# Hybrid Conformer/S5 layer on eight cores: the output tables F of the S5 group on GpSimd, E and the chunk states at earlier steps

## The chip, the cores and the metric

The kernel runs on the eight cores of one Trainium2 chip. Every core computes 256 of the 2048 tokens, and there is no exchange between cores: each works out for itself what it needs of the others. The metric is the time of one execution in microseconds on the device, that of the slowest core.

## The reference, cut to what matters

```python
h = rms_norm(x, mix_norm_pre)
proj = h @ w_in                        # conv value | conv gate | u, 512 columns each
c = silu(layer_norm(depthwise_conv(value * sigmoid(gate), w, b)))      # width 31
# S5: 32 groups of 16 channels, 64 complex states each, both directions
a_bar = exp(lam * dt)
b_bar = ((a_bar - 1) / lam) * b
bu = einsum("blgh,gph->blgp", u, b_bar)
states = associative_scan(a * s + bu)                                  # over 2048 tokens
y = real(einsum("blgp,ghp->blgh", states, c_mat))                      # forward + backward, + d * u
z = gelu(y); z = z * sigmoid(z @ glu_w + glu_b)
x = x + rms_norm(concat([c, z]) @ w_out, post)
h = rms_norm(x, ffn_norm_pre)
x = x + rms_norm((silu(h @ w_gate) * (h @ w_up)) @ w_down, ffn_post)   # hidden width 2816
```

## The kernel before, in words

**The scan by chunks.** The tokens are cut into chunks of CH = 8, so that a state has to be known only once a chunk. Tables made of the powers of a_bar carry the rest. G (`gg_product`, line 387) is made for a quarter of the groups (8 of 32) at a time; TensorE turns it into E (`s5_matrices`, line 1351), the matrix from the inputs of a chunk to its end state, and makes the short responses from it. F (`f_part`, lines 441 to 445) is the matrix from the state ahead of a chunk to its outputs, real and imaginary part, for each quarter six tensor operations of 128x1024: a product into F, a product into the scratch tile pt, and their difference, twice. F of quarters 0 and 1 lies over G's tiles, F of quarters 2 and 3 over E's, and can be made only when these have been used. The 256 tokens of a core need the end states of all others, so `chunk_states` computes in 12 rounds the states of all chunks, eight near rounds and four far ones; ScalarE copies each round to s_sb (`evacuate_states`), and VectorE folds each unit (two near rounds or one far round) by a tree of five levels (`fold`, `step`, lines 399 to 402). `evacuate_states` of a unit waits for the fold of two units earlier.

**The stages.** TensorE first projects u of all 2048 tokens in 32 steps of 128 input channels x 512 tokens; from step 8 on as three products of high and low parts (line 1252, twelve matmuls a step). ScalarE makes the high parts (x_hi), VectorE the low ones (`low_x`, line 815, and for w `low_w`, line 823). E, the rounds and the row scales (`send_rstd`, from VectorE's `rstd_diagonals`) stand in TensorE's order behind the steps that E_AT, ROUND_AT and BC_AT name. Then come the value and gate projections of the convolution (`value_gate`, line 1414, with rounds 8 and 9 behind the third and the fourth), the convolution as 31 taps of 4 matmuls with diagonal matrices that ScalarE makes (line 1434, rounds 10 and 11 behind taps 3 and 7), the output rounds `y_round` (lines 1505 and 1507), and behind them layer norm, GELU, GLU, the output projection and the FFN, all without any part of the change.

**The order.** There are no planners: each engine runs one hand-written list. On VectorE a helper `link` counts every operation into dve_chain and waits for it, unless it is given False. `tt`, `ts`, `stt` and `cmul` wait after each operation. VectorE's list is the last part of its block: low parts, products, powers, F, folds and scans in turn; it ends with the joining of the units, the scan inside the core's own chunks (lines 1163 to 1168) and the copies to x_y, for which `y_round` waits. SP issues all transfers of x and weights in one queue; `beside` names the unit of this queue behind which it also stores u to DRAM and loads it in another layout, and each of these waits in SP's queue for its data. GpSimd makes constants at the start and the low parts of the FFN's weights (`low_part`, line 428) from 350 us on, and nothing between.

Of the kernel before, what the change touches and what calls it, by code (L numbers as in the profile page):

```python
# [16 lines left out]
F32 = mybir.dt.float32  # L17
# [22 lines left out]
E_AT = (16, 18, 20, 22)  # L40
ROUND_AT = {23: 0, 24: 1, 25: 2, 26: 3, 28: 4, 29: 5, 31: 6}
# [17 lines left out]
def hybrid_encoder(nc, t):  # L59
# [51 lines left out]
    with ExitStack() as ctx:  # L111
# [31 lines left out]
        for n, w in SMALL:  # L143
# [63 lines left out]
        g1, g2 = g12[:, 0:G * H], g12[:, G * H:2 * G * H]  # L207

# [26 lines left out]
            bc_ready bc_copied u_ready u_raw u_evac u_stored dve_chain act_chain angle_ready trig_ready scaled_done  # L235
# [55 lines left out]
        def _(sp):  # L291
# [50 lines left out]
            def load_residual():  # L342
# [6 lines left out]
                for gain, n in ((gp_mix, "mix_norm_post"), (gp_ffn, "ffn_norm_post")):  # L349
# [6 lines left out]
                      ("x", 10): (lambda: store_u(0),), ("x", 13): (lambda: store_u(1), lambda: load_u(0), lambda: load_u(1)),  # L356
# [92 lines left out]
        def _(pool):  # L449
# [13 lines left out]
            for half, d in ((slice(0, NP_), 0), (slice(NP_, P), 1)):  # L463
# [3 lines left out]
                .then_inc(s["cq_ready"], 1)  # L467
            for i in range(W_FFN, NW):
                split_lo(i)

        @block.scalar
        def _(act):
# [162 lines left out]
            evacuate_states(4)  # L635
# [140 lines left out]
        def _(v):  # L776
            made = [0]

            def link(ins, wait=True):
# [3 lines left out]
                if wait:  # L783
                    v.wait_ge(s["dve_chain"], made[0])

# [12 lines left out]
            def cmul(out_re, out_im, ar, ai, br, bi, shape):  # L798
# [3 lines left out]
                p1 = g1[:, 0:n].rearrange(pat, **sizes)  # L802
                p2 = g2[:, 0:n].rearrange(pat, **sizes)
                tt(p1, ar, br, ALU.mult)
                tt(p2, ai, bi, ALU.mult)
                tt(out_re, p1, p2, ALU.subtract)
                tt(p1, ar, bi, ALU.mult)
                tt(p2, ai, br, ALU.mult)
                tt(out_im, p1, p2, ALU.add)

            def low_x(n):
# [4 lines left out]
                                x_hi[:, n % XR, :].bitcast(F32), ALU.subtract).then_inc(x_lo_done[n % XR], 1)  # L816

            def low_w(n):
# [5 lines left out]
                                ALU.subtract).then_inc(split_done[i], 1)  # L824
# [22 lines left out]
            def discretise_1():  # L847
# [5 lines left out]
                expm1(em, pow2, xr)  # L853
                ts(kk_, th, 1.0 / (2 * math.pi), MAGIC, ALU.mult, ALU.add)
                ts(kk_, kk_, MAGIC, None, ALU.subtract)
                for part in (6.28125, 0.0019350051879882812, 3.019915981956752e-07):
                    stt(th, kk_, -part, th, ALU.mult, ALU.add)
                ts(pv[:, HALF], th, 0.5)
                link(v.tensor_scalar(pv[:, HALF], pv[:, HALF], 1.5707964, -1.5707964, ALU.min, ALU.max))
                v.sem_inc(s["angle_ready"], 1)  # L860


            def discretise_2():

                v.wait_ge(s["trig_ready"], 2)
                stt(c1, hs, -2.0, hs, ALU.mult, ALU.mult)
                stt(sn, hs, 2.0, pv[:, HCOS], ALU.mult, ALU.mult)
                tt(ar1, em, c1, ALU.mult)
                tt(ar1, ar1, em, ALU.add)
                tt(ar1, ar1, c1, ALU.add)  # L870
                stt(ai, em, 1.0, sn, ALU.add, ALU.mult)
                ts(ar, ar1, 1.0, None, ALU.add)
                low_w(0)
                tt(den, lr, lr, ALU.mult)
                tt(t1_, li, li, ALU.mult)
                tt(den, den, t1_, ALU.add)
                link(v.reciprocal(den, den))
                low_w(1)
                tt(qr, ar1, lr, ALU.mult)
                tt(t1_, ai, li, ALU.mult)  # L880
                tt(qr, qr, t1_, ALU.add)
                tt(qr, qr, den, ALU.mult)
                tt(qi, ai, lr, ALU.mult)
                tt(t1_, ar1, li, ALU.mult)
                tt(qi, qi, t1_, ALU.subtract)
                tt(qi, qi, den, ALU.mult)
                over_h = lambda a: a.unsqueeze(2).broadcast_to([P, G, H])
                low_x(KD)
                cmul(bb[:, 0], bb[:, 1], over_h(qr), over_h(qi), b_in[:, 0], b_in[:, 1], [P, G, H])
                low_w(2)  # L890
                low_x(KD + 1)

            def discretise_3():
# [11 lines left out]
                low_w(3)  # L905
                low_w(4)
                low_x(KD + 2)
# [3 lines left out]

            def powers_for_f():

                for ri in range(2):
                    link(v.tensor_copy(pf[0:NP_, ri], pw[0:NP_, ri, 1:CH + 1].rearrange("p j g -> p g j")))
                    link(v.tensor_copy(pf[NP_:P, ri], pw[NP_:P, ri, CH:0:-1].rearrange("p j g -> p g j")))
# [43 lines left out]
            def real_products(q):  # L960
# [5 lines left out]
                link(gg_product(v, q, gg(q)[:, 0], 0, 0))  # L966
                link(gg_product(v, q, p2, 1, 1))
                link(v.tensor_tensor(gg(q)[:, 0], gg(q)[:, 0], p2, ALU.subtract))
                v.sem_inc(s["gg_made"], 1)

            def imaginary_products(q):

                link(gg_product(v, q, gg(q)[:, 1], 0, 1))
                link(gg_product(v, q, pt[:], 1, 0))
# [3 lines left out]
            def output_matrices(q, ri):  # L978
# [8 lines left out]
                if ri:  # L987
                    v.sem_inc(s["f_ready"], 1)
# [689 lines left out]
```

## Time and profile before

| | |
|---|---|
| median of 3 runs | 564.01 us (561.87 to 565.19) |
| the profiled execution | 560.11 us, span of its slowest core (2) 558.3 us |
| spans of the cores | 551.6 to 558.3 us |
| TensorE, weight loads | 506.0 us (91%), 419.4 us |
| VectorE, ScalarE, GpSimd | 283.4, 264.8, 166.1 us |
| granted TensorE clock, mean | 0.956 to 0.965 of 2.4 GHz |

The profile is of the slowest core unless a core is named. Busy time is the sum of an engine's operations; what bounds a stage is read from the chain of waits, which follows the last instruction back to what released it. In a timeline each row has the start and the length in us, the line of the kernel, the operation with its output and inputs, and in brackets the idle time of the engine before it and what ended it. Rows marked x2 or more are merged neighbours. DVE is VectorE, ACT ScalarE, POOL GpSimd, PE TensorE, SPq and ACTq queues that issue transfers.

### The profile page before, as it was taken

Reading aid. Unit: us, or ns where it says so; the run is one execution under the profiler, and the core shown is the slowest. Engines: PE = TensorE matmul, PEld = TensorE weight load, DVE = VectorE, ACT = ScalarE, POOL = GpSimd, SP = SyncE. Lnnn points to the kernel's source line nnn. Section 1 sums busy time; section 2 is a strip of 40 time slices with the busy share of each in tenths; the row PEclk is TensorE's granted clock in tenths of the full one; section 3 lists DMA queues with packets and bytes.
Section 4 is the critical chain, followed back from the end, with each engine's and each line's share of the span. In section 5 each row is a group of like instructions: output and inputs, shape, how many; then the busy total and the mean of one; then the engine's idle time right before and its main releaser. Section 6 shows DMA issues by size and latency. Waiting matters only on the chain.

```text
span 558.3 us, 7978 instructions; the slowest of 8 cores (551.6 to 558.3 us)
## 1 busy us (share of the span) xinstructions
PE 506.0 (91%) x3080; PEld 419.4 (75%) x3080; DVE 283.4 (51%) x658; ACT 264.8 (47%) x496; POOL 166.1 (30%) x82
## 2 busy tenths in 40 slices
PE   6994988998979979699579999699999999999995
PEld 4453767877767768588469764599999999988884
DVE  4189959899996999999932012331121211200004
ACT  3384465788471147497226421654343433453332
POOL 1300000000000000000000000558878788899880
PEclk9997899999899989799969899799999999999999
DMA  8676473824828450220040042535555555556522
GB/s 222 219 254 221 126 251 130 230 108 133 169 74 239 127 164 21 60 69 4 0 150 1 1 168 97 188 107 188 167 190 180 190 188 177 188 204 193 199 98 75
DMA packets 48310, 80.54 MB, mean 144 GB/s; under 512 B 23872, under 2 KB 29184, under 8 KB 48144
## 3 DMA queue, kind: packets, MB, share of 16 engines
q1 hardware_dynamic: 45680, 70.33, 39.9%
q10 hardware_dynamic: 2592, 9.70, 5.3%
q8 instruction: 24, 0.39, 0.3%
q14 instruction: 14, 0.11, 0.1%
HBM read 74.22 MB, written 5.80 MB: 143 GB/s over the span
## 4 chain that ended last, share of the span: by engine, by line
PE 59%; DVE 32%; DMA 3%; ACT 3%; issue 2%; SPq 0%; DVEq 0%; ACTq 0%
PE ps L1252 38%; PE ps L1482 5%; DVE t L399 3%; DVE t L401 3%; PE ps L1507 3%; DVE t L400 3%; DVE s_sb L402 2%; DMA raw<-in_w_units 2%; PE ps L1309 2%; DVE pt L443 2%; PE ps L1414 2%; PE ps L1505 1%; DVE x_lo L815 1%; PE ps L1351 1%; DMA raw<-in_x_units 1%
## 5 line engine op out<-in xcount | busy, mean ns | idle before, releaser
L428 POOL TENSOR_TENSOR w_lo<-raw,w_hi 128x1024 fp32r<-128x1024 f32 x66 | 158.4, 2416 | 364.3 <-ACT w_hi L488 364.3
L1252 PE MATMUL ps<-t_hi,w_hi 128*128 128x256 f32 x352 | 100.0, 284 | 0.0
L1252 PE MATMUL ps<-t_hi,w_lo 128*128 128x256 f32 x352 | 99.7, 283 | 0.0
L1252 PE MATMUL ps<-t_lo,w_hi 128*128 128x256 f32 x352 | 98.8, 281 | 0.0
L488 ACT ACTIVATE w_hi<-raw 128x1024 fp32r<-128x1024 f32 x66 | 67.2, 1055 | 34.3 <-PE ps L1252 28.7
L1252 PEld LDWEIGHTS ps<-t_lo,w_hi 128*128 128x128 f32 x352 | 67.0, 190 | 0.0
L1252 PEld LDWEIGHTS ps<-t_hi,w_hi 128*128 128x128 f32 x352 | 66.1, 188 | 0.1
L1252 PEld LDWEIGHTS ps<-t_hi,w_lo 128*128 128x128 f32 x352 | 65.9, 187 | 0.0
L1233 DVE TENSOR_TENSOR act_t<-act_t,ps 128x256 f32<-128x256 f32 x22 | 9.3, 422 | 99.5 <-ACT act_t L765 99.5
L1434 PE MATMUL ps<-cin,diag 128*128 128x256 f32 x248 | 56.7, 389 | 3.3 <-DVE cin L1051 3.1
L1434 PEld LDWEIGHTS ps<-cin,diag 128*128 128x128 f32 x248 | 47.9, 195 | 11.1 <-DVE cin L1051 3.2
L1252 PE MATMUL ps<-x_hi,w_hi 128*128 128x512 f32 x96 | 41.3, 430 | 7.1 <-DVE x_lo L815 7.1
L765 ACT ACTIVATE act_t<-ps 128x256 f32<-128x256 f32 x22 | 8.4, 384 | 76.0 <-PE ps L1252 76.0
L662 ACT ACTIVATE diag<-ident,cst 128x128 f32<-128x128 f32 x124 | 37.8, 388 | 5.7 <-PE ps L1434 5.7
L1252 PE MATMUL ps<-x_hi,w_lo 128*128 128x512 f32 x96 | 39.3, 409 | 0.0
L1252 PE MATMUL ps<-x_lo,w_hi 128*128 128x512 f32 x96 | 39.3, 409 | 0.0
L1198 DVE TENSOR_SCALAR part<-ssq 128x1 f32<-128x1 f32 x4 | 0.6, 152 | 71.8 <-ACT z_ch L728 71.8
L1252 PE MATMUL ps<-w_hi,hid_hi 128*128 128x512 f32 x88 | 34.8, 395 | 0.0
L1252 PE MATMUL ps<-w_lo,hid_hi 128*128 128x512 f32 x88 | 34.8, 395 | 0.0
L1252 PE MATMUL ps<-w_hi,hid_lo 128*128 128x512 f32 x88 | 34.8, 395 | 0.0
L1309 PE MATMUL ps<-raw,w_s 128*128 128x512 f32 x64 | 30.5, 642 | 2.4 <-DMA raw<-in_x_units 2.4
L1414 PE MATMUL ps<-cols,raw 128*128 128x288 f32 x128 | 32.4, 415 | 0.0
(233 smaller groups left out, 841.0 us busy)
## 6 DMA issues: line engine op xcount, KB each, us to landing
raw<-in_w_units SPq DMA_DIRECT2D x87, 512.0 KB, 4.3
rows<-in_x_rows ACTq DMA_DIRECT2D x16, 512.0 KB, 5.0
raw<-in_x_units SPq DMA_DIRECT2D x15, 512.0 KB, 5.5
u_scratch<-u_st SPq DMA_DIRECT2D x16, 256.0 KB, 3.1
u_sb<-u_scratch SPq DMA_DIRECT2D x16, 256.0 KB, 4.4
m_in<-t_scratch SPq DMA_DIRECT2D x32, 64.0 KB, 2.3
x_cols<-in_x_columns ACTq DMA_DIRECT2D x1, 1152.0 KB, 8.3
xb<-in_x_own SPq DMA_DIRECT2D x2, 512.0 KB, 3.8
```

Source lines behind the costliest of these rows:

```text
L399: link_(engine.tensor_tensor(b1, prev, pr.broadcast_to(shape), ALU.mult), False)
L400: link_(engine.tensor_tensor(b2, prev[:, ::-1], pi.broadcast_to(shape), ALU.mult))
L401: link_(engine.tensor_tensor(b1, b1, b2, ALU.add))
L428: engine.tensor_tensor(w_lo[:, i % RING, :], raw[:, n % RAW, :], w_hi[:, i % RING, :].bitcast(F32), ALU.subtract).then_inc(split_done[i % ...
L488: act.activation(w_hi[:, i % RING, :], raw[:, n % RAW, :], ACT.Copy).then_inc(whi_done[i % RING], 1)
L662: act.activation(diag[:, k % DR, c], ident[:], ACT.Copy, scale=conv_w[:, c, k:k + 1])\
L1252: last = pe_.matmul(o, l, r, start=start and n == 0, stop=stop and n == 2)
L1309: last = pe_.matmul(ps[:, m, :], w_s[:, W_U + n // 2, u_cols(n, m)], raw[:, at, n % 2 * UB:(n % 2 + 1) * UB], start=n == 0, stop=n == KD - 1)
L1414: last = pe_.matmul(ps[:, bank, 0:CIN], w[:, k], cols[:, k, :], start=k == 0, stop=k == KD - 1)
L1434: last = pe_.matmul(ps[:, c, 0:TOK], diag[:, k % DR, c], cin[:, c, TAP0 + k:TAP0 + k + TOK], start=k == 0, stop=k == TAPS - 1)
L1482: last = pe_.matmul(ps[:, 2 * n + a, :], act_[:, k % CT, toks], raw[:, place["w", i] % RAW, a * 512:(a + 1) * 512], start=k == 0, stop=k = ...
L1507: last = pe_.matmul(o, x_y[:, ri, g, :], place_[:, ri, g0 + g % GQ, :], start=False, stop=ri == 1)
```

## The change

1. All 24 operations of F are made by GpSimd in a list of its own, each waiting for the one before. The four copies of powers that F needs (pf) go there as well. F of quarters 0 and 1 waits until all E and responses are made, that of quarters 2 and 3 for the states of rounds 8 and 9.
2. E is turned behind steps 12, 14, 16 and 18 (before: 16 to 22), and the rounds of states begin behind step 21 (before: 23), round 4 inside the steps. SP's stores and loads of u(0) and u(1) stand one x unit earlier.
3. VectorE's operations that don't depend on each other no longer wait for each other: in `step`, `cmul`, the products of G, the discretisation and the last scan, which alternates between two pairs of scratch tiles. The low parts of u's weights stand in front of or between the stages of the discretisation. A fold is one piece, where it was cut in two with low_x between; `forward_powers` stands ahead of `left_rstd`.

```diff
-E_AT = (16, 18, 20, 22)
-ROUND_AT = {23: 0, 24: 1, 25: 2, 26: 3, 28: 4, 29: 5, 31: 6}
+E_AT = (12, 14, 16, 18)
+ROUND_AT = {21: 0, 22: 1, 24: 2, 25: 3, 27: 4, 29: 5, 31: 6}
...
-                      ("x", 10): (lambda: store_u(0),), ("x", 13): (lambda: store_u(1), lambda: load_u(0), lambda: load_u(1)),
+                      ("x", 9): (lambda: store_u(0),), ("x", 12): (lambda: store_u(1), lambda: load_u(0), lambda: load_u(1)),
...
-            link_(engine.tensor_tensor(b1, prev, pr.broadcast_to(shape), ALU.mult), False)
-            link_(engine.tensor_tensor(b2, prev[:, ::-1], pi.broadcast_to(shape), ALU.mult))
-            link_(engine.tensor_tensor(b1, b1, b2, ALU.add))
-            link_(engine.tensor_tensor(o, cur, b1, ALU.add))
+            first = link_(engine.tensor_tensor(b1, prev, pr.broadcast_to(shape), ALU.mult), False)
+            link_(engine.tensor_tensor(b2, prev[:, ::-1], pi.broadcast_to(shape), ALU.mult), False)
+            engine.wait_ge(s["dve_chain"], first)
+            link_(engine.tensor_tensor(b1, b1, cur, ALU.add))
+            link_(engine.tensor_tensor(o, b1, b2, ALU.add))
...
+            def powers_for_f():
+                pool.wait_ge(s["powers_ready"], 1)
+                pool.wait_ge(s["cq_ready"], 6)
+                for ri in range(2):
+                    pool.tensor_copy(pf[0:NP_, ri], pw[0:NP_, ri, 1:CH + 1].rearrange("p j g -> p g j"))\
+                        .then_inc(s["pf_made"], 1)
...
+            def in_turn(ins):
+                done_[0] += 1
+                ins.then_inc(s["pool_chain"], 1)
+                pool.wait_ge(s["pool_chain"], done_[0])
+
+            def output_matrix(q, part):
+                if part == 0 and q == 0:
+                    pool.wait_ge(s["pf_made"], 4)
+                    pool.wait_ge(s["gg_made"], 2 * QUARTERS)
+                    pool.wait_ge(s["l_ready"], QUARTERS)
+                    pool.wait_ge(s["et_ready"], 4 * QUARTERS)
+                if part == 0 and q >= 2:
+                    pool.wait_ge(s["st_ready"], 2 * (round_of(QUARTERS + q - 2) + 1))
+                f_part(pool, in_turn, q, part, pt[:])
+                if part == 5:
+                    pool.sem_inc(s["f_ready"], 1)
+
+            powers_for_f()
+            for q in range(QUARTERS):
+                for part in range(6):
+                    output_matrix(q, part)
             for i in range(W_FFN, NW):
                 split_lo(i)
...
-            evacuate_states(4)
             evacuate_states(5)
```

VectorE's list from the second quarter on, after the change (before, `powers_for_f` and `output_matrices(0, 0)` stood around doubled_powers and chunk_powers, `output_matrices(0, 1)` behind low_x(30), folds 0 to 2 were cut in two with low_x(27), (29) and (31) between, and the other `output_matrices` stood around folds 5 to 7):

```diff
+            doubled_powers(range(0, LEVELS + 1))
             low_x(23)
+            chunk_powers()
             low_x(24)
+            v.wait_ge(s["pf_made"], 4)
             low_x(25)
+            fold(0)
             low_x(26)
             rstd_diagonals(3)
             low_x(27)
+            fold(1)
+            low_x(28)
             scale_u(2)
             low_x(29)
             add_d()
             low_x(30)
+            fold(2)
             low_x(31)
+            forward_powers()
             left_rstd()
             normalise_columns()
             scale_u(3)
             gate_conv(0)
             fold(3)
             gate_conv(1)
             scan_runs(range(1, RUN // 2))
             gate_conv(2)
             fold(4)
             gate_conv(3)
             scan_runs(range(RUN // 2, RUN))
-            output_matrices(1, 0)
             fold(5)
-            output_matrices(1, 1)
-            output_matrices(2, 0)
-            output_matrices(2, 1)
             fold(6)
-            output_matrices(3, 0)
-            output_matrices(3, 1)
             fold(7)
```

## Rows read from the trace of the kernel before

**Rows 1.** The page: busy us, share of the span and instructions of each engine.

```profile
PE 506.0 (91%) x3080; PEld 419.4 (75%) x3080; DVE 283.4 (51%) x658; ACT 264.8 (47%) x496; POOL 166.1 (30%) x82
```

**Rows 2.** The chain of waits: start us, us, what; a projection step, the last copies.

```profile
94.18 2.80 PE ps L1252 x12
...
281.67 0.77 DVE x_y L1172 x2
```

**Rows 3.** Timeline of TensorE: start us, us, line, operation, count, idle before and releaser.

```profile
140.55 0.54 PE L1252 MATMUL ps<-x_hi,w_hi 128*128 128x512 f32 x1 [2.50 <-DVE x_lo L815]
...
166.34 24.36 PE L1414 MATMUL ps<-cols,raw 128*128 128x288 f32 x96
...
190.63 2.09 PE L1365 MATMUL ps<-u_sb,ef 128*64 128x64 f32 x64
...
205.79 8.81 PE L1434 MATMUL ps<-cin,diag 128*128 128x256 f32 x32 [3.11 <-DVE cin L1051]
...
232.67 40.41 PE L1434 MATMUL ps<-cin,diag 128*128 128x256 f32 x184
...
282.46 0.60 PE L1505 MATMUL ps<-m_sb,u_own 128*32 128x128 f32 x2 [9.38 <-DVE x_y L1172]
...
282.85 1.06 PE L1507 MATMUL ps<-f_sb,x_y 128*32 128x128 f32 x4
...
292.48 0.60 PE L1507 MATMUL ps<-f_sb,x_y 128*32 128x128 f32 x4
```

**Rows 4.** Groups by form: count, busy us, mean ns; the scratch product of F.

```profile
L443 DVE TENSOR_TENSOR pt<-pf,cc 128x1024 f32<-128x1024 f32 x8 | 9.8, 1225 | 0.3
```

**Rows 5.** Timeline of VectorE, columns of rows 3.

```profile
108.64 0.19 DVE L787 TENSOR_TENSOR g<-qr_t 128x32 f32<-128x32 f32 x1
...
127.25 0.96 DVE L399 TENSOR_TENSOR t<-s_sb,qr_t 128x768 f32<-128x768 f32 x1
...
128.12 0.95 DVE L400 TENSOR_TENSOR t<-s_sb,qi_t 128x768 f32<-128x768 f32 x1
...
129.11 0.96 DVE L401 TENSOR_TENSOR t<-t 128x768 f32<-128x768 f32 x1
...
155.70 0.69 DVE L815 TENSOR_TENSOR x_lo<-raw,x_hi 128x512 fp32r<-128x512 f32 x1
...
175.66 0.46 DVE L1051 TENSOR_TENSOR cin<-ps,sig 128x288 f32<-128x288 f32 x1 [3.82 <-ACT sig L646]
...
197.46 0.68 DVE L399 TENSOR_TENSOR t<-s_sb,qr_f 128x512 f32<-128x512 f32 x1
```

**Rows 6.** Timelines of GpSimd and VectorE around the first x_diag.

```profile
352.83 2.35 POOL L428 TENSOR_TENSOR w_lo<-raw,w_hi 128x1024 fp32r<-128x1024 f32 x1 [0.24 <-ACT w_hi L488]
...
354.35 0.91 DVE L1221 TENSOR_SCALAR x_diag<-ident,rstd 128x128 f32<-128x128 f32 x1
...
359.78 0.29 DVE L1221 TENSOR_SCALAR x_diag<-ident,rstd 128x128 f32<-128x128 f32 x1
```

**Rows 7.** A stretch: busy us and count per engine, granted clock, DMA share, GB/s.

```profile
141.00:144.20 3.20, 3.20 (x9) 2.53 (x8) 3.13 (x4) 0.00 (x0) 0.00 (x0) 0.50 0.97 253
```

**Rows 8.** Timelines of GpSimd and VectorE on core 4, at 14 us.

```profile
14.37 1.49 POOL L461 TENSOR_SCALAR cc<-cc 128x512 f32<-128x512 f32 x1 [10.96 <-DMA dd<-in_s_d]
...
14.00 1.02 DVE L796 SCALAR_TENSOR_TENSOR pv<-pv 128x32 f32<-128x32 f32 x3
...
15.06 0.18 DVE L791 TENSOR_SCALAR pv<-pv 128x32 f32<-128x32 f32 x1
...
15.28 0.62 DVE L859 TENSOR_SCALAR pv<-pv 128x32 f32<-128x32 f32 x1
```

**Rows 9.** VectorE on core 2: the same three operations.

```profile
15.73 0.65 DVE L796 SCALAR_TENSOR_TENSOR pv<-pv 128x32 f32<-128x32 f32 x3
```

**Rows 10.** GpSimd's low parts, ns min/median/max: beside VectorE, then beside nothing.

```profile
L428 POOL TENSOR_TENSOR w_lo<-raw,w_hi x1: 2472/2472/2472, 371.3 to 371.3; 128x1024 fp32r<-128x1024 f32 x1
...
L428 POOL TENSOR_TENSOR w_lo<-raw,w_hi x3: 2401/2402/2408, 494.7 to 499.5; 128x1024 fp32r<-128x1024 f32 x3
```

More of the change, by code:

```diff
@@ L207, in hybrid_encoder, with scratch_of @@
         g1, g2 = g12[:, 0:G * H], g12[:, G * H:2 * G * H]
+        beside_g12 = pt[:].rearrange("p g h j -> p (g h j)")
+        def scratch_of(n):
+            if 4 * n <= 2 * G * H:
+                return [g12[:, i * n:(i + 1) * n] for i in range(4)]
+            return [a[:, i * n:(i + 1) * n] for a in (g12, beside_g12) for i in range(2)]
         gg_even, bb, pe, s_sb, z_tok = over(
@@ L852, in discretise_1 @@
                 tt(th, li, dt_, ALU.mult)
[L853 to L858, printed above, removed]
+                kr, r, pol = pv[:, 20], pv[:, 21], pv[:, 22]
+                stt_ahead = lambda o, a, s1, b: link(v.scalar_tensor_tensor(
+                    out=o, in0=a, scalar=s1, in1=b, op0=ALU.mult, op1=ALU.add), False)
@@ new lines, in discretise_1 @@
+                n = link(v.scalar_tensor_tensor(out=pol, in0=pol, scalar=1.0 / 24, in1=r, op0=ALU.add, op1=ALU.mult), False)
+                v.wait_ge(s["dve_chain"], m)
+                link(v.tensor_copy(pow2, pvi[:].bitcast(F32)), False)
+                v.wait_ge(s["dve_chain"], n)
+                for c in (1.0 / 6, 0.5, 1.0):
+                    stt(pol, pol, c, r, ALU.add, ALU.mult)
+                tt(pol, pol, pow2, ALU.mult)
+                stt(em, pow2, -1.0, pol, ALU.add, ALU.add)
@@ new lines, in discretise_2 @@
+                v.wait_ge(s["dve_chain"], sine)
+                link(v.scalar_tensor_tensor(out=ai, in0=em, scalar=1.0, in1=sn, op0=ALU.add, op1=ALU.mult), False)
+                v.wait_ge(s["dve_chain"], product)
+                product = tt_ahead(ar1, ar1, em, ALU.add)
+                v.wait_ge(s["dve_chain"], squares)
+                squares = tt_ahead(den, den, t1_, ALU.add)
+                v.wait_ge(s["dve_chain"], product)
+                tt_ahead(ar1, ar1, c1, ALU.add)
+                v.wait_ge(s["dve_chain"], made[0])
@@ L910, in discretise_3 @@
                     link(v.tensor_copy(pe[NP_:P, ri], pw[NP_:P, ri, 0:CH].rearrange("p j g -> p g j")))
[L912 to L916, printed above, removed]
+                v.sem_inc(s["powers_ready"], 1)
             def doubled_powers(levels):
@@ L1059, in _ @@
             v.wait_ge(s["consts_in"], 48)
+            low_w(0)
+            low_w(1)
             discretise_2()
+            low_x(8)
+            low_w(2)
+            low_x(9)
             discretise_3()
+            low_w(3)
+            low_w(4)
+            low_x(10)
             low_w(5)
@@ L1115, in _ @@
             scale_u(3)
-            fold(2, range(LEVELS - 3, -1, -1))
             gate_conv(0)
@@ L1120, in _ @@
             scan_runs(range(1, RUN // 2))
-            forward_powers()
             gate_conv(2)
@@ L1157, in _ @@
             shape = [P, 2, G, RUN - 1]
[L1158 to L1168 removed]
+            n = 2 * G * (RUN - 1)
@@ L1169, in _ @@
+            v.wait_ge(s["dve_chain"], made[0])
             v.sem_inc(s["scanned"], 1)
```

199 lines of the change are left out of this document (116 added, 83 removed).

## The prediction, made before the changed kernel had run

> **What bounds the kernel now.** I read the page first. VectorE is busy for 283 of 558 us and GpSimd only for 166 [rows 1], nearly all of it after 350 us, where it makes the low parts of the FFN's weights. Then the chain of waits: up to about 45 us it mixes transfers, ScalarE and VectorE, then it is VectorE's up to 75 us, TensorE's from 88 to 123 us, and VectorE's again until the scan's last copy [rows 2]. What comes after is TensorE's own and moves as one piece.
>
> The timeline of TensorE shows what a shorter VectorE chain can give back. The gate projections start at 166.34, the far rounds of states at 190.63, the convolution at 205.79 after 3.11 us for the last gate_conv, and its last part ends at 232.67 + 40.41 = 273.1 [rows 3]. Only then does TensorE stand idle, 9.38 us, for VectorE's copies of the scan. So whatever VectorE saves, the output rounds can't start before the convolution ends, and that follows from its start: 273.1 - 205.8 = 67.3 us, set by TensorE's taps, ScalarE's diagonals and the loads between them, none of which the change touches.
>
> **The change with free engines.** First I work out the schedule as if GpSimd and VectorE never met.
>
> F leaves VectorE: 24 operations of 1.225 us (eight stand in the row, the other sixteen are alike) [rows 4], 30 us with the gaps, of which about 23 stand behind 205 us. Operations that no longer wait for the one before start 0.87 us apart instead of 0.99 (at 128x768) [rows 5], so each wait that is removed saves 0.12 us: about 1 us a quarter of products and 0.6 us a fold. Two low parts of weights (0.6 us each) move into VectorE's wait for the sines. Together that brings the first rstd_diagonals from 52 to 48 us.
>
> E turned from step 12 then runs as TensorE reaches it: with 2.8 us a step [rows 2] and some 3 us a quarter of E, step 12 ends at about 61 and the last quarter at 90.5 us (112 before), and VectorE reaches doubled_powers at 91 instead of 108.6 [rows 5]. SP's queue is moved too: the four stores of u(0) and u(1) and the loads behind them stand one x unit earlier, and the x units behind them wait for scale_u. Round 0 waits about 1 us for its u, at 102 us; I cost the rest at nothing, because x units 13 to 15 still land before their steps.
>
> Two waits are new. VectorE waits for pf_made ahead of low_x(25), but GpSimd's four copies can start at 44 us and are 50 us early. GpSimd waits for E and for rounds 8 and 9, and behind F in its queue are only the low parts of the FFN's weights, of which the first runs at 350 us today (the second stands in the rows at 352.83) [rows 6]; F ends 100 us earlier even at twice its price.
>
> But fold(0) needs the states of round 1, at 112.5 us, so VectorE, out of work at 102.6, loses 10 us. Then low_x(28) stands behind all of fold(1) (125.7 to 134.6), and TensorE waits 4.8 us for it; low_x(31) stands behind all of fold(2), whose states come at 147.7: 147.7 + 8.9 + 0.6 = 157.2, where it started at 155.70 before [rows 5]. A wait of 2.5 us already put a step at the lower clock (1.2 GHz, 0.50 of full, behind 140.55) [rows 3, 7], so I let step 31 run at half speed. The gate projections then start at 168.2, 2 us later than before, and the 20 us that E gained are gone.
>
> From there on: VectorE still waits for the first gate (3.82 us before, 8 to 10 now) [rows 5], the last gate_conv is ready before ScalarE's first diagonals, and the convolution starts at 206.8, 1 us later; its end is 274.1. VectorE, without 23 us of F, without forward_powers (4 us, done in the wait) and with some 5 us of removed waits, has scanned by 260, 14 us ahead. So TensorE goes on at once: 282.46 - 274.1 = 8.4 us gained. And the first two output rounds run without the idle time before them at the full clock, where their four matmuls take 0.60 us and not 1.06 [rows 3]: 5.1 us of rounds become 2.6, another 2.5. **Free engines: -10.9 us.**
>
> **What two engines do to each other.** This is the point at which I don't take the -10.9. In the kernel before, GpSimd and VectorE hardly ever work at the same time, but where they do, the trace shows that they exclude each other:
> - x_diag, a TENSOR_SCALAR of 128x128, takes 0.29 us alone and 0.91 us beside GpSimd: it starts 1.5 us into GpSimd's 2.35 us (352.83 to 355.18) and ends at 355.26, 0.08 us after it [rows 6].
> - On core 4 three SCALAR_TENSOR_TENSORs with two inputs in SBUF take 1.02 us where GpSimd's operation starts beside the third, and 0.65 us alone [rows 8, 9]. So it isn't one kind of VectorE operation only. The next one passes in 0.18 us, 0.7 us into GpSimd's 1.49, and the one behind it is held again, 0.62 us against 0.18, until GpSimd ends at 15.86.
> - GpSimd's operation that starts on the heels of a two-input VectorE operation takes 2.472 us instead of 2.40 [rows 10].
>
> F on GpSimd is 24 operations of 128x1024, the shape of w_lo: 2.40 us each [rows 10], 58 us, all with inputs in SBUF. Bounds: below, 1.2 us of VectorE lost for each (half of the operation is open to VectorE, as the gap on core 4 hints); above, 2.9 us (twice the 1.49 us of the 128x512 operation, if broadcast inputs are as slow [rows 8]). I take 2.40, since the nearest row, x_diag, shows no opening in the second half. VectorE's own turns come in between, about two small operations for one of GpSimd's.
>
> *First half.* F(0) and F(1), 12 operations, may start when E is turned, at 90.5 us, and VectorE is then at the thirty small operations of doubled_powers; low_x(23), which TensorE needs at 109, stands behind them. 12 x 2.40 = 28.8 us. Of these the 10 us in which VectorE would have waited for the states of round 1 are no loss, nor some 3 us in later waits: +16 us at the gate projections, with the bounds +4 (12 x 1.2 = 14.4, less 10) and +22 (12 x 2.9 = 34.8, less 13).
>
> *Second half.* F(2) waits for round 8 and F(3) for round 9, so 12 more operations start at the end of round 8 (190.63 + 2.09 in the kernel before [rows 3], 194.7 in the free schedule) and run without a pause beside fold(4), 20 operations and 6.9 us long, which stands ahead of the last gate_conv (its first one at 197.46) [rows 5]. Free of GpSimd the convolution would start 206.8 - 194.7 = 12.1 us behind round 8. With two VectorE operations for one of GpSimd's, ten of GpSimd's fall ahead of it: 10 x 2.40 + 6.9 of fold + 0.5 of the gate = 31.4 us, so +19. Bounds: three for one, seven of them, 16.8 + 7.4 = 24.2, +12 (ten at 1.2 us: 19.4, +7); one for one, all twelve, 28.8 + 7.4 = 36.2, +24 (at 2.9 us 42.2, +30). What GpSimd still holds up behind gate_conv(3) lies in the 14 us that VectorE is ahead.
>
> The sum: -10.9 + 16 + 19 = +24 us on the profiled execution's 560.1, 584. The median of the runs is 564.0, 3.9 us more, so I predict **588 us**.
>
> The Trainium skill, "SBUF — State Buffer", section "Who interferes with whom", says the same more strictly: a VectorE instruction with two SBUF inputs and a GpSimd instruction that reads SBUF exclude each other, and the one behind is blocked for the whole of the other instruction. The traces agree in the blocking; on core 4 they show an opening in the middle. By the page alone, one for one, the sum would be -10.9 + 16 + 24 = +29, 593 us.
>
> **The rivals.**
> - *F hides (faster).* GpSimd gets its turn only where VectorE waits anyway, or VectorE's 1024-wide inputs pass it. For it: GpSimd has 300 idle us, F is needed only after 282 us, and the openings of core 4. Against it stand x_diag and core 4 [rows 6, 8]. It gives -10.9: 553 us. It decides where less than about 1.2 us is lost for each operation of F, since the 10 us of waits in the first half then take most of it.
> - *Half the price (no change).* 1.2 us for each: -10.9 + 4 + 7 = 0, 564 us.
> - *The broadcast operations are slow and the turns are one for one*: -10.9 + 22 + 30 = +41, 605 us.
> - In all of these E's early turning brings nothing by itself. Were its 20 us kept up to the gate projections, each would be lower by up to the 14 us by which VectorE is ahead of the convolution; against that stand low_x(28) and low_x(31), each behind a whole fold.
>
> **How the numbers follow.** Exclusion at about the full price, 0.75, range 572 to 606 (from three for one to slow broadcasts one for one); half the price, 0.12; F hides, 0.13. A measurement can tell some 0.5% (2.8 us) from no change. Slower: 0.75 and a share of the half-price case, 0.78; same 0.07; faster 0.15. The range takes in the half-price case and the near side of the hidden one, 555 to 606.
>
> **What would show it.** In the profile after: GpSimd's F from about 91 us, each 2.4 us or longer; VectorE's small operations of doubled_powers, 0.19 us now, stretched to over 2 us, one in two or three; TensorE waiting over 10 us for low_x(23); the fold ahead of the last gate_conv over 20 us long where it took 7; the convolution starting at 235 to 250; no idle time between its end and the output rounds, and these at 0.60 us. I am wrong if VectorE's operations keep their lengths beside F (then 553), or if GpSimd's are stretched instead. If the convolution starts at 207 and the rounds still wait, the scan is later than I think.

## The result

The changed kernel takes 582.3 us (median of 4 runs, 581.8 to 594.8) against 564.6 us (4 runs of the kernel before on the same chip): 1.031 times the time before, 95% interval 1.025 to 1.037. In some runs, as that of 594.8 us, the cores of one die are granted a lower clock and end later: the ratios and intervals here leave such runs out, the medians take in every run. It is slower by about 18 us, where 24 were predicted: 588 us, with 582.3 in the range of 555 to 606. The profiled execution took 581.8 us; its slowest core is core 0 (in the profile before it was core 2).

The page after, the row that answers to [rows 1]:

```profile
PE 507.5 (88%) x3080; PEld 420.9 (73%) x3080; DVE 283.9 (49%) x630; ACT 264.6 (46%) x496; POOL 222.4 (38%) x110
```

GpSimd has 56 us more. But VectorE, which gave away 29 us of F, is as busy as before (283.9 us, 283.4 before). A busy time that stays when work leaves is waiting that the profile books as work. Without F at all (e1 below) VectorE is busy for 240.5 us, so 43 us of the 283.9 are waiting inside its own operations.

From the turned E on, the two engines now work at the same time. Timelines of GpSimd and VectorE after (core 0), merged by start (columns of [rows 3]; an operation of VectorE in doubled_powers was 0.19 us before [rows 5]):

```profile
91.24 2.05 POOL L449 TENSOR_TENSOR f_sb<-pf,cc 128x1024 f32<-128x1024 f32 x1 [43.12 <-PE ps L1452]
...
95.47 2.69 POOL L453 TENSOR_TENSOR f_sb<-f_sb,pt 128x1024 f32<-128x1024 f32 x1
...
95.86 2.34 DVE L1011 COPY qr_t<-pw 128x32 f32<-128x32 f32 x1
...
100.31 1.99 POOL L451 TENSOR_TENSOR pt<-pf,cc 128x1024 f32<-128x1024 f32 x1
...
100.41 1.94 DVE L834 TENSOR_TENSOR g<-qi_t,qr_t 128x32 f32<-128x32 f32 x1
...
102.27 0.18 DVE L834 TENSOR_TENSOR qr_t<-g 128x32 f32<-128x32 f32 x1
...
102.38 2.42 POOL L453 TENSOR_TENSOR f_sb<-f_sb,pt 128x1024 f32<-128x1024 f32 x1
...
102.38 0.19 DVE L837 TENSOR_TENSOR qi_t<-g 128x32 f32<-128x32 f32 x1
...
102.61 2.24 DVE L834 TENSOR_TENSOR g<-qr_t 128x32 f32<-128x32 f32 x1
...
104.77 0.18 DVE L834 TENSOR_TENSOR g<-qi_t 128x32 f32<-128x32 f32 x1
```

Follow the ends. The operation of 100.41 ends at 102.35, 0.05 us behind GpSimd's (102.30). Then two operations of VectorE pass at 0.18, issued before or just as GpSimd's next one begins, and the third, issued 0.2 us after GpSimd has begun, ends at 104.85, with GpSimd's end at 104.80. So one operation of VectorE lasts as long as one of GpSimd's, and one to three small ones slip through where GpSimd goes from one operation to the next. In both stretches with F, on all eight cores, every operation of VectorE that is issued 0.1 us or more into one of GpSimd's is held to that one's end.

The second half, VectorE's fold(4) after and the gate behind it. The same 20 operations took 7.3 us on this core before; the first two rows are the first and the last of them there, the others are of the kernel after:

```profile
195.62 0.68 DVE L399 TENSOR_TENSOR t<-s_sb,qr_f 128x512 f32<-128x512 f32 x1
...
202.76 0.19 DVE L402 TENSOR_TENSOR far<-s_sb,t 128x32 f32<-128x32 f32 x1
...
209.46 1.87 DVE L406 TENSOR_TENSOR t<-s_sb,qr_f 128x512 f32<-128x512 f32 x1 [0.50 <-ACT s_sb L610]
...
213.62 2.84 DVE L409 TENSOR_TENSOR t<-t,s_sb 128x512 f32<-128x512 f32 x1
...
225.56 2.06 DVE L410 TENSOR_TENSOR s_sb<-t 128x256 f32<-128x256 f32 x1
...
229.88 0.28 DVE L407 TENSOR_TENSOR t<-s_sb,qi_f 128x128 f32<-128x128 f32 x1
...
237.52 0.19 DVE L410 TENSOR_TENSOR far<-t 128x32 f32<-128x32 f32 x1
...
237.85 0.46 DVE L1128 TENSOR_TENSOR cin<-ps,sig 128x288 f32<-128x288 f32 x1
```

The fold takes 28.3 us. Twelve of its first thirteen operations are held, one by each of GpSimd's twelve (208.84 to 236.42); only the one at 229.88 slips through, issued 0.01 us before GpSimd's next begins. The last seven run at their own length, when GpSimd is done.

What TensorE makes of it. Its timeline after answers to [rows 3]:

```profile
120.03 0.79 PE L1353 MATMUL ps<-x_hi,w_hi 128*128 128x512 f32 x1 [9.23 <-DVE x_lo L866]
...
148.98 0.79 PE L1353 MATMUL ps<-x_hi,w_hi 128*128 128x512 f32 x1 [4.78 <-DVE x_lo L866]
...
171.56 0.79 PE L1353 MATMUL ps<-x_hi,w_hi 128*128 128x512 f32 x1 [10.14 <-DVE x_lo L866]
...
206.66 2.09 PE L1466 MATMUL ps<-u_sb,ef 128*64 128x64 f32 x64
...
238.37 9.00 PE L1535 MATMUL ps<-cin,diag 128*128 128x256 f32 x32 [19.65 <-DVE cin L1128]
...
305.69 0.41 PE L1606 MATMUL ps<-m_sb,u_own 128*32 128x128 f32 x2
...
305.93 0.60 PE L1608 MATMUL ps<-f_sb,x_y 128*32 128x128 f32 x4
```

The last wait of 9.38 us [rows 3] is gone, and the rounds run at 0.60 us from the first; in its place stand 9.23, 4.78, 10.14 and 19.65 us. The windows of the two stretches with F on GpSimd: start and end, length, then busy us and count of PE, PEld, DVE, ACT and POOL, the granted clock, the DMA share and GB/s:

```profile
91.00:118.20 27.20, 17.85 (x87) 12.83 (x85) 27.02 (x31) 15.80 (x32) 25.85 (x12) 0.89 0.60 188
208.80:236.40 27.60, 9.92 (x96) 7.82 (x96) 26.90 (x14) 6.99 (x20) 26.60 (x12) 0.73 0.34 96
```

VectorE is "busy" for all 27 us, with only 31 and 14 operations in them. Twelve operations of GpSimd take 26.8 and 27.6 us, 2.23 and 2.30 us each with the gap.

### The profile page after: what moved, and what is told of

It is laid out like the page before. It is cut to its first block, busy times and chain, and to the rows that moved or that the text cites. A ratio compares the mean times of both kernels' runs of the same rounds, so it can differ in the third digit from the quotient of the medians.

```text
span 580.0 us, 7967 instructions; the slowest of 8 cores (569.4 to 580.0 us)
## 1 busy us (share of the span) xinstructions
PE 507.5 (88%) x3080; PEld 420.9 (73%) x3080; DVE 283.9 (49%) x630; ACT 264.6 (46%) x496; POOL 222.4 (38%) x110
## 4 chain that ended last, share of the span: by engine, by line
PE 65%; DVE 23%; DMA 4%; ACT 4%; issue 2%; SPq 1%; DVEq 0%; ACTq 0%
PE ps L1353 36%; PE ps L1535 9%; PE ps L1583 4%; PE ps L1515 4%; DVE g L834 3%; DMA raw<-in_w_units 2%; PE ps L1608 2%; DVE t L406 2%; DVE x_lo L866 2%; DVE t L409 2%; DVE s_sb L410 2%; DVE t L407 2%; PE ps L1410 2%; PE ps L1466 1%; DMA raw<-in_x_units 1%
## 5 line engine op out<-in xcount | busy, mean ns | idle before, releaser
L1353 PE MATMUL ps<-t_lo,w_hi 128*128 128x256 f32 x352 | 99.4, 282 | 0.0
L534 ACT ACTIVATE w_hi<-raw 128x1024 fp32r<-128x1024 f32 x66 | 67.1, 1053 | 34.4 <-PE ps L1353 25.2
L1353 PE MATMUL ps<-x_hi,w_hi 128*128 128x512 f32 x96 | 43.9, 458 | 28.2 <-DVE x_lo L866 25.0
L1353 PEld LDWEIGHTS ps<-x_hi,w_hi 128*128 128x128 f32 x96 | 20.3, 212 | 35.2 <-DVE x_lo L866 25.0
L449 POOL TENSOR_TENSOR ef<-pf,cc 128x1024 f32<-128x1024 f32 x4 | 8.3, 2067 | 91.1 <-PE ps L1466 90.8
L1353 PE MATMUL ps<-x_lo,w_hi 128*128 128x512 f32 x96 | 41.6, 434 | 0.0
L1353 PE MATMUL ps<-x_hi,w_lo 128*128 128x512 f32 x96 | 41.4, 431 | 0.0
```

What stands on the lines that cost most here:

```text
L534: act.activation(w_hi[:, i % RING, :], raw[:, n % RAW, :], ACT.Copy).then_inc(whi_done[i % RING], 1)
L1353: last = pe_.matmul(o, l, r, start=start and n == 0, stop=stop and n == 2)
```

## Where the time went, by stages

Single cores mislead here, since the cores of one run stand up to 6 us apart at the first states before and 8 to 12 us in the changed kernel and its variants. So this table takes, from TensorE's timeline of each of the 8 cores, the first instruction of each stage, and gives the median over the cores of each stage's length, in us. "States" is round 0, "gate" the gate projections, "conv" the convolution, "output" the first output round, "mean" the row for the convolution's mean (L1525 before, L1626 after). The runs e1 to e11 are told below.

| kernel | to states | states to gate | gate to conv | conv to output | output to mean |
|---|---|---|---|---|---|
| before | 112.9 | 50.2 | 38.6 | 76.6 | 7.9 |
| changed | 98.2 | 80.2 | 55.1 | 67.1 | 5.4 |
| e1, no F | 98.0 | 67.9 | 37.4 | 67.3 | 5.4 |
| e2, F(0), F(1) | 98.0 | 80.7 | 37.4 | 67.3 | 5.4 |
| e3, F(2), F(3) | 99.7 | 68.9 | 55.6 | 67.3 | 5.4 |
| e4, memsets | 102.7 | 69.6 | 37.7 | 67.3 | 5.4 |
| e5, F on VectorE | 99.4 | 68.6 | 37.4 | 67.4 | 5.4 |
| e6, low parts first | 100.8 | 56.8 | 40.1 | 65.6 | 5.4 |
| e7, before with F moved | 114.6 | 68.6 | 59.9 | 68.8 | 5.4 |
| e8, F halved | 102.2 | 78.6 | 46.0 | 68.8 | 5.4 |
| e9, columns first | 100.4 | 49.1 | 38.3 | 67.4 | 5.4 |
| e10, e9 with late E | 126.9 | 50.8 | 38.1 | 67.2 | 5.4 |
| e11, e9 with F on GpSimd | 99.3 | 60.7 | 56.4 | 67.6 | 5.4 |

## The experiments

**e1, e2, e3: F taken off GpSimd, wholly and by halves.**

```diff
-                f_part(pool, in_turn, q, part, pt[:])
+                if q == 0 and part == 0:
+                    in_turn(pool.memset(f_sb[:], 0.0))
```

e2 has `if q < 2:` ahead of f_part and no memset, e3 the memset and `if q >= 2:`.

> The changed kernel without the 24 operations of F on GpSimd (one memset fills f_sb in their place, so F is left out of the result; all waits and semaphores stay). Theory (free engines -10.9 us, and the rest is exclusion): 553 us, gate projections at about 168, convolution at about 207, no idle time before the output rounds. Rival (the new order, low_x behind whole folds and the two new waits, is what costs the time): still 575 to 582, gate projections at 180 or later.

> Only F(0) and F(1) are computed, on GpSimd beside doubled_powers; F(2) and F(3) are left out of the result. Theory: 553 + 15 = 568 us, gate projections at 183 as in the changed kernel, convolution about 15 us later than without F, at 222. Rival (VectorE is 10 us early in the first half and hides it): 553 to 556, gate projections at 168 to 171.

> Only F(2) and F(3) are computed, on GpSimd from the end of round 8 on; F(0) and F(1) are left out of the result (one memset fills them). Theory: 553 + 17 = 570 us, gate projections at 168, convolution about 30 us behind round 8, at 223 to 225. Rival (the wait for the diagonals or the 14 us by which the scan is ahead hide it): 553 to 558.

Measured: e1 555.7 us, 0.988 of before (interval 0.981 to 0.995); e2 564.3, 1.001 (0.999 to 1.004); e3 574.8, 1.020 (1.013 to 1.027). I had 553, 568 and 570. The operations of F alone turn a kernel that is 1.2% faster into one that is 3.1% slower, so the rival that blamed the new order for the loss has fallen. In the table the first half costs 80.7 - 67.9 = 12.8 us between states and gate, the second 55.6 - 37.4 = 18.2 us between gate and conv, and the changed kernel shows both, 12.3 and 17.7. The total times add up less evenly (+8.6 and +19.2 over e1), since the slowest core decides: in e1 the output starts at 278.8 us on the slowest core and at 270 on the median one, in e2 at 286.6 and 284.

The windows over the same two stretches in e1, to be laid beside those above. In the first, VectorE is busy for 13.3 us, half of it, with twice the operations, and TensorE runs at full clock. The third row is VectorE's wait for the states ahead of fold(0), which GpSimd's first dozen fills in the changed kernel; the last is the convolution's start, which now waits for ScalarE's diagonals.

```profile
91.00:118.00 27.00, 24.43 (x128) 18.94 (x125) 13.32 (x62) 19.73 (x39) 3.53 (x1) 1.00 0.79 239
208.80:236.40 27.60, 20.80 (x186) 17.43 (x182) 21.39 (x55) 15.89 (x46) 0.00 (x0) 0.88 0.27 73
...
114.96 0.96 DVE L406 TENSOR_TENSOR t<-s_sb,qr_t 128x768 f32<-128x768 f32 x1 [10.66 <-ACT sw L629]
...
211.26 8.84 PE L1536 MATMUL ps<-cin,diag 128*128 128x256 f32 x32 [1.97 <-ACT diag L708]
```

**e4: memsets in F's place.**

```diff
-                f_part(pool, in_turn, q, part, pt[:])
+                o = f_at[q][0][:, part // 3, f_at[q][1]:f_at[q][1] + GQ, :]
+                in_turn(pool.memset(pt[:] if part % 3 == 1 else o, 0.0))
```

> GpSimd's 24 operations of F become 24 memsets of the same 128x1024 at the same places and in the same chain: it writes as much and reads nothing (F is left out of the result). Theory (what excludes VectorE is that GpSimd reads SBUF): VectorE's operations keep their 0.18 to 0.7 us, 553 to 556 us. Rival (GpSimd's writing holds VectorE as well): the operations of doubled_powers are stretched beside each memset, and the time lies between 565 and 582 by the length of a memset.

Measured: 559.2 us in the median of four runs (555.7, 557.8, 560.5 and 607.6), against 562.9 for the kernel before beside them. That is a little above the 553 to 556 I gave and 3.5 us above e1, where the changed kernel is 27 above. By stages the memsets cost 1.7 and 0.3 us over e1 where F costs 12.3 and 17.7, though GpSimd is working in the same places. The timelines of e4, GpSimd's and VectorE's, and behind them two rows of its core 7:

```profile
91.60 0.99 POOL L507 MEMSET f_sb<- 128x1024 f32 x1 [44.28 <-PE ps L1453]
...
92.64 0.95 POOL L507 MEMSET pt<- 128x1024 f32 x1
...
93.66 1.97 POOL L507 MEMSET f_sb<- 128x1024 f32 x2
...
91.58 1.04 DVE L1012 COPY qr_t<-pw 128x32 f32<-128x32 f32 x1
...
92.66 0.97 DVE L1013 COPY qi_t<-pw 128x32 f32<-128x32 f32 x1
...
93.67 0.19 DVE L835 TENSOR_TENSOR g<-qr_t 128x32 f32<-128x32 f32 x1
...
93.88 0.18 DVE L835 TENSOR_TENSOR g<-qr_t,qi_t 128x32 f32<-128x32 f32 x1
...
92.84 1.96 POOL L507 MEMSET f_sb<- 128x1024 f32 x2
...
92.78 1.13 DVE L842 TENSOR_SCALAR qi_t<-qi_t 128x192 f32<-128x192 f32 x1
```

The thirty TENSOR_TENSORs of doubled_powers keep their 0.18 us beside the memsets: GpSimd at work doesn't hold them, GpSimd reading SBUF does. But a COPY that meets a memset is held to its end (0.97 to 1.04 us for 128x32), and so is a TENSOR_SCALAR (1.13 us for 128x192 on core 7, 0.26 for the same operation of the changed kernel when F(1) is done). So there are two kinds of exclusion, and a few operations that read one tensor are what the memsets hold. The Trainium skill, "SBUF — State Buffer", section "Who interferes with whom", says just this: a VectorE instruction with two SBUF inputs contends with a GpSimd instruction that reads SBUF and not with one that only writes it, and a copy or a TENSOR_SCALAR can enter a mode that takes the whole shared pair of ports. e4 agrees in which operations are held; the mode itself no run here shows.

**e8: F's operations cut in two.**

```diff
-                f_part(pool, in_turn, q, part, pt[:])
+                for half in range(2):
+                    f_part(pool, in_turn, q, part, pt[:], half)
```

f_part then takes 4 of a quarter's 8 groups, 128x512, at a time.

> The changed kernel with each of GpSimd's operations of F cut into two of 128x512, 48 instead of 24, the same work. Theory (the engines take turns by whole operations, one for one, so a small VectorE operation waits for the length of one GpSimd operation): the 20 operations of fold(4) wait for some 20 operations of 1.1 to 1.2 us, so the fold takes 22 to 26 us and not 28; 575 to 580 us. Rival (GpSimd holds the port until its queue of F is empty, or VectorE's share is one of time): 581 to 585, the same as the changed kernel.

Measured: 573.4 us, 1.021 of before (1.017 to 1.026), below the 575 to 580 I gave. That is 9 us less than the changed kernel by the medians and some 6 by the ratios, though GpSimd does 7 us more (229.8 us on the page). fold(4) takes 19.2 us, from 209.58 to 228.79, and not 28.3, less than the 22 to 26 I gave; the wait for the last gate_conv falls from 19.65 to 10.62. VectorE's and TensorE's rows of e8:

```profile
213.55 1.44 DVE L410 TENSOR_TENSOR s_sb<-t 128x512 f32<-128x512 f32 x1
...
225.12 0.21 DVE L407 TENSOR_TENSOR t<-s_sb,qi_f 128x64 f32<-128x64 f32 x1
...
225.50 0.97 DVE L410 TENSOR_TENSOR s_sb<-t 128x64 f32<-128x64 f32 x1
...
229.45 10.14 PE L1538 MATMUL ps<-cin,diag 128*128 128x256 f32 x32 [10.62 <-DVE cin L1131]
```

Fifteen of the fold's twenty operations are held, each to the end of one of GpSimd's shorter ones; five slip through. So turns go by whole operations: an operation of VectorE waits for one operation of GpSimd, and the shorter that is, the less it waits. That GpSimd holds VectorE until its queue is empty, or that the two share time, has fallen.

**e7: F moved in the kernel before, nothing else.** The diff is the pool's F loop of the change, with pf still made on VectorE, and VectorE's eight calls of output_matrices taken out.

> The kernel before with one thing changed: the 24 operations of F stand on GpSimd, F(0) and F(1) from the turned E on, F(2) and F(3) from rounds 8 and 9 on. Theory (the exclusion costs as much whatever the order is): about 15 us in the first half, where low_x(24) and (25) stand behind doubled_powers, and 19 in the second, less the 9 us of F's own time that VectorE saves ahead of the gate: 575 to 585 us. Rival (it needs the new order, in which doubled_powers stands right behind E): 560 to 570.

Measured: 590.8 us, 1.051 (1.045 to 1.056), above my 575 to 585. The stages rise by 18.4 and 21.3 us, and 7.8 come back ahead of the output and 2.5 in the rounds. In the old order E is turned when TensorE needs low_x(24) at once, and no wait of VectorE's takes up a part: its first one of over 0.5 us behind the turned E comes at 141.27 and is 0.70 us long, where in e1 it is 10.66. TensorE, core 0:

```profile
129.86 0.79 PE L1270 MATMUL ps<-x_hi,w_hi 128*128 128x512 f32 x1 [17.04 <-DVE x_lo L840]
...
239.50 10.07 PE L1452 MATMUL ps<-cin,diag 128*128 128x256 f32 x32 [24.23 <-DVE cin L1076]
```

So F on GpSimd alone costs 5%, and with the rest of the change it is 3%.

**e5: F back on VectorE, put into its waits.**

```diff
             low_x(25)
+            output_matrices(0, 0)
+            output_matrices(0, 1)
             fold(0)
...
             low_x(30)
+            output_matrices(1, 0)
+            output_matrices(1, 1)
             fold(2)
...
             fold(6)
+            output_matrices(2, 0)
+            output_matrices(2, 1)
             fold(7)
+            output_matrices(3, 0)
+            output_matrices(3, 1)
```

> The changed kernel with F back on VectorE, 24 operations of 1.22 us, and all else as changed: F(0) ahead of fold(0), F(1) ahead of fold(2), F(2) ahead of fold(7), F(3) behind it. Without F this order was at 555.7 us, with VectorE idle for 10.7, 9.6 and 7.5 us ahead of those folds and its last copies of the scan 12 us ahead of the convolution's end. Theory (F costs VectorE only its own 29 us, and they fit in these waits): 555 to 558 us. Rival (each wait is shorter than the 7.3 us put into it once other things shift, or F's place delays a low part): 560 to 567.

Measured: 0.988 of before (0.982 to 0.993), median 559.3 us of five runs (553.7 to 562.2). That is e1's ratio: on VectorE the whole of F costs nothing that can be measured (the intervals leave room for some 3 us), and on GpSimd it costs 27 us by the medians and 24 by the ratios (1.031 against 0.988).

**e6: the low parts ahead of the folds.**

```diff
+            low_x(26)
             fold(0)
-            low_x(26)
             rstd_diagonals(3)
             low_x(27)
-            fold(1)
             low_x(28)
             scale_u(2)
             low_x(29)
+            fold(1, range(LEVELS - 1, LEVELS - 3, -1))
+            low_x(30)
+            fold(1, range(LEVELS - 3, -1, -1))
             add_d()
-            low_x(30)
+            low_x(31)
             output_matrices(1, 0)
             output_matrices(1, 1)
             fold(2)
-            low_x(31)
```

> As e5, and the low parts of x stand ahead of the folds: low_x(26) ahead of fold(0), low_x(28), scale_u(2) and low_x(29) ahead of fold(1), low_x(30) inside it, low_x(31) and F(1) ahead of fold(2). Theory (the 4.8 and 10.1 us for which TensorE waited for low_x(28) and low_x(31) are what ate E's 20 us): gate projections 12 to 17 us earlier than in e5, near 157, and the time 541 to 549 us, less than the whole gain because the scan on VectorE then ends about when the convolution does. Rival (states come no earlier, or the loads of the weights set the gate projections): 553 to 558.

Measured: 543.6 us, 0.969 (0.964 to 0.975). Both waits of TensorE are gone, and states to gate takes 56.8 us and not 68.6 (e5), the bottom of what I expected. What is left is in its timeline:

```profile
156.16 4.18 PE L1533 MATMUL ps<-cols,raw 128*128 128x288 f32 x8 [7.24 <-DVE cols L1113]
```

**e9: the columns ahead of half of fold(2).**

```diff
             low_x(31)
             output_matrices(1, 0)
-            output_matrices(1, 1)
-            fold(2)
-            forward_powers()
+            fold(2, range(LEVELS - 1, LEVELS - 3, -1))
             left_rstd()
             normalise_columns()
             scale_u(3)
+            fold(2, range(LEVELS - 3, -1, -1))
+            forward_powers()
+            output_matrices(1, 1)
             gate_conv(0)
```

> As e6, and VectorE makes the normalised columns and scales u(3) after the first two levels of fold(2), with half of F(1) ahead of it and the other half ahead of gate_conv(0). In e6 TensorE waited 7.2 us for the columns and VectorE 5.7 us for the first gate. Theory (both waits go, and the scan on VectorE then ends about when the convolution does): 536 to 540 us. Rival (the gate's own weights or ScalarE set the gate projections, or VectorE's scan becomes the bound): 542 to 545, with idle time on TensorE ahead of the output rounds.

Measured: 534.5 us, 0.952 (0.949 to 0.955), 1.5 us below what I expected. This version beats both kernels. On core 0 TensorE has no wait for VectorE left between the first states and the output rounds (two of the eight cores still wait 2.4 and 2.8 us for the last gate_conv), and the output rounds follow the convolution without a pause (TensorE, core 0):

```profile
190.98 8.84 PE L1554 MATMUL ps<-cin,diag 128*128 128x256 f32 x32 [1.96 <-ACT diag L704]
...
255.73 2.75 PE L1554 MATMUL ps<-cin,diag 128*128 128x256 f32 x12
258.41 0.41 PE L1625 MATMUL ps<-m_sb,u_own 128*32 128x128 f32 x2
```

**e10: e9 with E and the states as late as before.** E_AT and ROUND_AT have the values of the kernel before, and ScalarE's evacuate_states(4) stands where it stood there.

> As e9, with E turned from step 16 and states from step 23 as in the kernel before. Theory (once no low part stands behind a fold, the early turning keeps what it gains, about 20 us at the first round of states less what the waits ahead of the folds absorb): 8 to 18 us slower than e9. Rival (VectorE's waits absorb it all, the early turning is worth nothing): within 2 us of e9.

Measured: 561.9 us, 1.001 (0.999 to 1.004), 27 us above e9 and more than the 8 to 18 I gave. The states start at 126.9 and not at 100.4, and no later stage gives anything back. Part of that is e10's own: the VectorE order is still that of an early E, so x's low parts stand behind products that wait for E (VectorE waits 7.20 and 9.18 us for it), and TensorE waits 6.53 us twice, as here, and 4.69 us a third time:

```profile
85.52 0.80 PE L1373 MATMUL ps<-x_hi,w_hi 128*128 128x512 f32 x1 [6.53 <-DVE x_lo L864]
```

The kernel before, with an order made for its late E, had the states at 112.9. So of the 26.5 us I put some 12.5 (112.9 to 100.4) to the early turning and the rest to the mismatch of e10; no run separates them further.

**e11: e9 with F on GpSimd.** VectorE's calls of output_matrices go, and the pool's loop is that of the changed kernel.

> As e9 (534.5 us), with the 24 operations of F on GpSimd as in the changed kernel and nothing else different. Theory (exclusion costs 24 times about 2.2 us of VectorE less the waits it fills, and e9's order has hardly a wait left to fill): 565 to 575 us, 30 to 40 above e9, more than the 27 between the changed kernel with and without F. Rival (with the low parts ahead of the folds TensorE no longer feels what VectorE loses): 540 to 555.

Measured: 567.7 us, 1.000 of before (0.995 to 1.005), 33 us above e9 by the medians, as I had said, and 27 by the ratios (1.000 against 0.952), less than my 30. By stages 11.6 and 18.1 us, the same two prices as in the changed kernel: they belong to the two engines and hardly to the order. TensorE waits for the last gate_conv again:

```profile
211.25 9.07 PE L1549 MATMUL ps<-cin,diag 128*128 128x256 f32 x28 [20.25 <-DVE cin L1140]
```

## Why the prediction was right, and where it was off

The sign, the mechanism and the two places were right; three sizes, the turns in the fold and a part of the evidence were not.

- **Free engines, -10.9 us.** Measured by e1: -7.2 on the medians (555.7 against 562.9), by stages on the median core -14.9 + 17.7 - 1.2 - 9.3 - 2.5 = -10.2. The steps inside stand: the 10 us for which VectorE waits ahead of fold(0) are 10.7, TensorE's 4.8 us for low_x(28) is 4.78, the convolution starts 0.4 us later (202.8 against 202.4 on the median core; I had 1), the output 9 us earlier (I had 8.4), and the rounds give 2.5. What I missed is that the time is that of the slowest core. Before, the last core starts the states 5.8 us behind the first (115.4 and 109.7), in e1 10.7 us (104.8 and 94.2), so the slowest core gains less than the median one: its output starts 3.6 us earlier (278.8 against 282.5) and not 9. In e1 the four latest cores wait 0.8 to 2.1 us for the load of u(0) ahead of round 0, where I had 1; why the cores drift apart was not tried.
- **low_x(31).** I had step 31 start 1.5 us later than before and the gate projections 2 us later; between the states and the gate the stages of e1 show +17.7 us against 14.9 gained ahead of them, and the median core starts the gate projections 1.9 us later (165.4 against 163.5). The row of step 31 shows 10.14 us of waiting. So the prediction was right that low_x(28) and low_x(31) eat what the early E gains, and e6 and e9 show what stood there to be had: 20 us over e5 by the ratios (0.952 against 0.988).
- **GpSimd's operations, 2.40 us each.** This term was mis-sized. The nearest row was right for the subtraction (2.34 us at least, 2.40 in the median), but the products with broadcast inputs took 1.95 at least and 2.0 in the median, and the dozen 26.8 us instead of 28.8. The first half cost 12.3 us and not 16: 2 us are the shorter operations, and 14.5 us of waits were filled where I had taken off 13.
- **The second half, +19 us.** Measured 17.7, and by e3 18.2. I counted from the end of round 8: 12.1 us to the convolution without GpSimd, 31.4 with it. Measured on core 0 are 11.9 us in e1 and 29.6 in the changed kernel (238.37 - 206.66 - 2.09), and the other cores agree within 0.03 us. The parts were off in both directions. Not ten but all twelve of GpSimd's operations stand ahead of the gate, each 2.3 us with the gap and not 2.4. And of the 7.4 us for the fold and the gate that I added to them only 1.95 lie behind GpSimd's end (236.42 to 238.37), since a held operation's own length passes mostly inside GpSimd's turn. Twelve in place of ten would have made my sum 36.2, so that 31.4 came within 2 us is in part luck. Between two and three operations of VectorE for one of GpSimd's is what the 128x32 ones of doubled_powers reach; in the fold it was one for one.
- **The two low bounds.** They rested on core 4, where an operation passed in the middle of one of GpSimd's [rows 8]. In the changed kernel none does. The Trainium skill's rule that the one behind is blocked for the whole of the other instruction ("SBUF — State Buffer", section "Who interferes with whom") held for F's operations; 593, by one for one in the fold, was too high for the reason just told. What let the operation on core 4 pass stays open.
- **The evidence.** x_diag, on which I took the full 2.40, and the two TENSOR_SCALARs of core 4 read one tensor, and e4 shows that this kind is held by GpSimd's writing as well. F meets VectorE's operations with two inputs, which e4 shows to be a case of its own. For these the trace before had two rows alone: the third SCALAR_TENSOR_TENSOR of core 4, which ended at 15.02 and not at GpSimd's 15.86 [rows 8], and GpSimd's 2.472 us [rows 10]. That both kinds were held alike beside F's operations was not to be read from them.
- **The rivals.** *F hides* would have needed less than 1.2 us lost for each operation; fold(4) lost 1.8, as it took 28.2 us beside twelve of GpSimd's operations and 6.7 in e1. Its time, 553, is near that of e1, where F is gone (555.7). *Half the price* and *slow broadcast operations* have fallen by the same rows.
- **The sum.** 24 became 21.7 us on the profiled executions (560.1 to 581.8). The other 3.4 us of the miss are the step from there to the median: I carried over 3.9 us, and after the change it is 0.5. The lower end of the range does not follow from its terms: three for one in the second half gives -10.9 + 16 + 12 = +17, 581 us, and not 572.
- **What would show it.** Seen as said: F from 91.24, about one in three of VectorE's small operations stretched, fold(4) over 20 us, the convolution at 238.4, no idle time ahead of the output rounds and these at 0.60 us. Not as said: GpSimd's products took 2.0 us where I had 2.4 or longer for each operation, the stretched operations 1.8 to 2.35 us where I had over 2, and the wait for low_x(23) was 9.23 us, where I had over 10.

## What to carry to other kernels

Before work is moved to an idle engine, look for the rows where the two engines meet, however few, and price the move by the length of the moved operations, once for each of them that runs while the other engine has work on the path, less the waits that they fill: an estimate on the high side, as the 27.6 us of F's second half cost 17.7. Check too that the rows are of the kind that will meet, with one input or two. An idle engine isn't free room: here 29 us of F cost nothing that can be measured in VectorE's own waits, and 24 to 27 us on an engine that was 70% idle. And where an early start gains nothing, ask what eats it: each short operation that TensorE needs belongs ahead of the long one, also when its turn seems to come later.

## What the hardware showed that I had not expected

- A copy on VectorE is held by a GpSimd memset (0.97 to 1.04 us for 128x32, against 0.18 for a TENSOR_TENSOR in the same stretch), and so is a TENSOR_SCALAR (1.13 us for 128x192, against 0.26); a TENSOR_TENSOR is not.
- GpSimd's products of 128x1024 with broadcast inputs took 2.0 us in the median and the plain subtraction of the same size 2.40, so here broadcast inputs were not slow; the two differ in more than that, and no run separates them.
- Cut in two, GpSimd's operations gave VectorE back 9 us of 28 in one fold, at 7 us more of GpSimd's time.
- TensorE's granted clock was 0.89 and 0.73 on average in the two stretches (1.00 and 0.88 in e1, with the same windows). Behind the wait of 9.23 us for low_x(23) it was 0.50, the lower level (1.2 GHz), from 120 to 123 us, and the matmuls of 128x512 took 0.63 us; from 130 to 139 us, at 1.00, they took 0.40:

```profile
120.00:123.00 3.00, 2.97 (x7) 2.39 (x8) 2.76 (x18) 0.60 (x2) 0.00 (x0) 0.50 0.45 170
130.00:139.00 9.00, 9.00 (x54) 7.82 (x53) 5.45 (x20) 8.41 (x18) 0.00 (x0) 1.00 0.01 3
```
